# Splitting one wait into two: which half of a moving tile each TensorE product waits for

**Profile.** One profiled execution on the slowest core, in us unless ns is written; L12 is line 12 of the kernel. 1 busy time (PEld: TensorE's weight loads), 2 busy tenths in 40 slices (PEclk: granted clock), 3 DMA queues, 4 the chain that ended last, 5 costly groups with the idle time before them and its releaser, 6 DMA issues.

```text
span 2106.9 us, 41520 instructions
## 1 busy us (share of the span) xinstructions
PE 2078.0 (99%) x13482; PEld 1975.4 (94%) x13482; DVE 1617.3 (77%) x2678; ACT 1184.3 (56%) x2082; POOL 415.4 (20%) x306
## 2 busy tenths in 40 slices
PE   8999999999999999999999999999999999999997
PEld 6888888889989999999999999999999999999997
DVE  6555566666766986888788899888878887777776
ACT  5343455445555555555777777555555555655554
POOL 0000000000000000000666676333322322111110
PEclk9999999999999999999999999999999999999998
DMA  7765554445556456666777777888989897888884
GB/s 245 236 193 183 182 175 157 154 141 186 190 187 233 164 170 219 209 214 230 249 253 252 250 247 242 310 320 318 347 301 331 311 332 260 293 294 290 289 289 152
DMA packets 141089, 505.50 MB, mean 240 GB/s; under 512 B 16159, under 2 KB 19103, under 8 KB 140631
## 3 DMA queue, kind: packets, MB, share of 16 engines
q1 hardware_dynamic: 116072, 414.42, 58.3%
q0 software_dynamic: 24768, 90.19, 12.3%
q10 hardware_dynamic: 174, 0.05, 0.0%
HBM read 500.36 MB, written 4.24 MB: 239 GB/s over the span
## 4 chain that ended last, share of the span: by engine, by line
PE 95%; DVE 3%; issue 1%; DMA 1%; ACT 0%; DVEq 0%; SPq 0%; ACTq 0%
PE ps L1679 35%; PE ps L1686 19%; PE ps L1962 19%; PE ps L1966 11%; PE ps L1708 5%; PE ps L1944 2%; DVE lo L1047 1%; PE ps L1787 1%; PE ps L1805 1%; PE ps L1796 0%; DMA raw<-w_down 0%; DMA x_t<-x_t 0%; DVE score_b L1355 0%; DVE idx_now L1357 0%; DVE top_now L1361 0%
## 5 line engine op out<-in xcount | busy, mean ns | idle before, releaser
L1047 DVE TENSOR_TENSOR lo<-raw,hi 128x1024 fp32r<-128x1024 f32 x760 | 925.7, 1225 | 353.5 <-PE ps L1686 200.3
L637 ACT CAST hi<-raw 128x1024 fp32r<-128x1024 f32 x760 | 791.3, 1047 | 295.8 <-DMA raw<-w_down 229.8
L1679 PE MATMUL ps<-move_u,hi 128*128 128x428 f32 x2048 | 435.1, 360 | 0.0
L1962 PE MATMUL ps<-act_now,hi 128*128 128x428 f32 x2048 | 427.6, 359 | 1.7 <-DVE x L1628 1.2
L1962 PEld LDWEIGHTS ps<-act_now,hi 128*128 128x128 f32 x2048 | 377.7, 190 | 14.3 <-DVE x L1628 2.5
L1679 PE MATMUL ps<-move,hi 128*128 128x512 f32 x1536 | 379.3, 395 | 9.7 <-ACT hi L637 9.7
L1679 PEld LDWEIGHTS ps<-move_u,hi 128*128 128x128 f32 x2048 | 371.5, 189 | 11.0
L1679 PEld LDWEIGHTS ps<-move,hi 128*128 128x128 f32 x1536 | 281.5, 189 | 63.2 <-issue 9.7
L645 ACT COPY upper<-ps 128x214 f32<-128x214 f32 (+1 forms) x224 | 79.0, 353 | 440.6 <-PE ps L1679 440.1
L1966 PEld LDWEIGHTS ps<-act_now,lo 128*128 128x128 f32 x2048 | 251.4, 192 | 2.7 <-issue 0.9
L1686 PEld LDWEIGHTS ps<-move_u,lo 128*128 128x128 f32 x2048 | 248.4, 191 | 3.9 <-DVE lo L1047 1.8
(11 more groups left out here) (210 smaller groups left out, 1658.5 us busy)
## 6 DMA issues: line engine op xcount, KB each, us to landing
raw<-w_u SPq DMA_DIRECT2D x256, 512.0 KB, 4.2
raw<-w_down SPq DMA_DIRECT2D x256, 512.0 KB, 5.9
raw<-w_qk SPq DMA_DIRECT2D x68, 512.0 KB, 4.3
raw<-w_gate SPq DMA_DIRECT2D x64, 512.0 KB, 3.8
raw<-w_out SPq DMA_DIRECT2D x32, 512.0 KB, 4.0
raw<-w_pq SPq DMA_DIRECT2D x32, 512.0 KB, 3.4
raw<-w_v SPq DMA_DIRECT2D x28, 512.0 KB, 4.2
raw<-w_o SPq DMA_DIRECT2D x24, 512.0 KB, 4.3
```

Source lines behind the costliest of these rows:

```text
L637: nc.scalar.copy(hi[slot][:], raw[slot][:]).then_inc(hi_ready, 1)
L1047: nc.vector.tensor_tensor(lo[s % LOS][:], raw[s % RAW][:], hi[s % RAW][:].bitcast(F32), ALU.subtract).then_inc(lo_ready, 1)
L1679: ins = nc.tensor.matmul(ps[bank][:, 0:2 * w], hi[slot][:, col:col + P], m, start=begins, stop=ends)
L1962: return nc.tensor.matmul(ps[d][:, 0:2 * TD], hi[s % RAW][:, d * P:(d + 1) * P], act_now[s % ACTS][:], start=begins, stop=ends)
```

**Timings so far.**

| what | value |
|---|---|
| time, median of 3 runs | 2111.24 us (2110.08 to 2111.83) |
| the profiled execution, its time and its span | 2108.71 us, 2106.9 us |
| TensorE matmul busy | 2078.0 us, 99% |
| TensorE weight load busy | 1975.4 us, 94% |
| VectorE, ScalarE, GpSimd busy | 77%, 56%, 20% |
| share of TensorE in the chain that ended last | 95% |
| first matmul starts at | 9.74 us |
| granted TensorE clock, mean of the span | 0.996 |

**Task.**

```python
h = rms_norm(x, norm_mix_g[layer])
proj = jnp.einsum('bsd,de->bse', h, w_in[layer])
...
merged = jax.nn.sigmoid(ga) * ya + jax.nn.sigmoid(gb) * yb
x = x + merged @ w_out[layer]
h = rms_norm(x, norm_ffn_g[layer])
x = x + peer_ffn(h, ...)
```

**Modification.** In the first body of both projections, a high product now waits (`there`) for the low half of its tile, in even and odd chunks alike, and a low product of an odd chunk waits (`there_high`) for the high half of its tile alone. Before, the odd chunk's low products waited for the low half, and the highs behind them waited for no tile. The odd chunk's highs so gain eight waits in each of the two bodies, and the body's second odd chunk gains eight waits that were met long before.

```diff
-            def products(c, slot, lslot, items, last, there=None, w=T):
+            def products(c, slot, lslot, items, last, there=None, there_high=None, w=T):
                 def highs():
                     for n, (bank, col, m, begins, ends) in enumerate(items):
-                        if there and not last:
+                        if there:
                             there(n)
                         ins = nc.tensor.matmul(ps[bank][:, 0:2 * w], hi[slot][:, col:col + P], m, start=begins, stop=ends)
                 def lows():
                     for n, (bank, col, m, begins, ends) in enumerate(items):
-                        if there and last:
-                            there(n)
+                        if there_high and last:
+                            there_high(n)
...
+            def x_hi_there(n):
+
+                pe.wait_ge(x_hi, 8 + n + 1)
...
-            body("qk", 0, there=x_there)
+            body("qk", 0, there=x_there, there_high=x_hi_there)
...
+            def merged_hi_there(n):
+
+                pe.wait_ge(merged_hi, 8 + n + 1)
-            body("out", 0, there=merged_there)
+            body("out", 0, there=merged_there, there_high=merged_hi_there)
```

More of the change, by code:

```diff
@@ L1711, in added, with body @@
                 ins.then_inc(chunk_used, 1)
-            def body(name, it, src=move, after=None, before=None, there=None, how=products):
+            def body(name, it, src=move, after=None, before=None, there=None, there_high=None, how=products):
                 c0, b0 = CHUNK0[name], BLOCK0[name]
                 wide = {"w": TD} if name == "u" else {}
+                if there_high:
+                    wide["there_high"] = there_high
                 src = move_u if name == "u" else src
```

**Predicted.** The prediction took TensorE to bound the kernel almost everywhere, but not where the change acts. Gains of 1.4 us in the first projection and 0.9 in the output projection made 2.3 us, giving 2108.9 us, range 2107.4 to 2110.9.

**Outcome.** The edit hardly moved the run time (-0.15%).

| | before | after |
|---|---|---|
| median of 18 runs each | 2109.0 us (2104.74 to 2112.07) | 2106.02 us (2103.68 to 2110.84) |
| ratio, 95% interval | | 0.9985 (0.9979 to 0.9991) |
| profiled execution, time and span | 2108.71 us, 2106.9 us | 2107.09 us, 2105.3 us |

The kernel is faster by 0.15%; of 2109.0 us that is 3.2 us, interval 1.9 to 4.4; the two medians stand 2.98 us apart.

What follows compares the result with a forecast made beforehand.

Steps and rivals of the forecast that it cites:

- The base: Whole kernel: a gain of 2.3 us, 0.11%, taken from 2111.24 us, giving 2108.9 us.
- The first projection's lead: Kernel start: chunk 1's lows no longer wait for VectorE's low halves; highs behind them end 1.8 us sooner.
- Where part of that lead goes: Chunk 5: VectorE's `lo` has 1.2 us of slack; of the lead 1.2 to 1.6 us stay, say 1.4.
- The output projection: Output projection: TensorE's 0.89 us stand for the last tile's low half disappears, 0.9 us gained.
- The added waits: Both projections: the added waits are met already when reached and should cost nothing.
- Both gains reach the end: Behind both places TensorE has hardly a wait, so 1.4 + 0.9 = 2.3 us should reach the end.

Runs made afterwards that it cites:

- the first four experiments: Against the kernel before: first projection alone, ratio 1.0002; output projection alone, 0.9998; all waits but no earlier start, 0.9999; the changed kernel again, 0.9989.

**Why the prediction missed on the time and not on the gain.**

The main cause of the measured 3.2 us (1.9 to 4.4): TensorE starts low products as soon as the high half they read is made, where they had waited for VectorE's low half as well. That takes 1.42 us out of the first projection's start and 1.14 us out of the output projection's, 2.56 us together; a second trace of the changed kernel has 1.44 and 1.14. With one place changed alone, only that place became shorter, by 1.44 or 1.45 us and by 1.14 us; with every added wait but no earlier start, neither did.

**The base: missed, and this is the step that put the time outside the range.** The forecast took its gain of 2.3 us from 2111.24 us, the median of three runs, and gave 2108.9 us within 2107.4 to 2110.9. Measured were 2106.02. Over 18 runs the kernel before had a median of 2109.0, 2.24 us lower, and single runs from 2104.74 to 2112.07. Three runs between 2110.08 and 2111.83 looked tight and weren't the middle; the profiled execution, at 2108.71 us, already lay below all three. From 2109.0 the same gain comes to 2106.7 us, and 2106.02 is another 0.7 us less. A range of 3.5 us round a base known from three runs was too narrow.

**The first projection's lead: right.** The odd chunk's highs were to start 1.8 us sooner; they did by 1.76, and by 1.78 or 1.79 in the other traces with this part. (The forecast's own two times, 17.5 and 19.4 us, lie 1.9 apart and not 1.8.)

**Where part of that lead goes: right in size, in part by luck.** 0.4 us were to be lost at chunk 5, the first odd chunk of the second body, where VectorE adds up the squares of the norm. The lead fell from 1.76 to 1.42 us, but nearly all of it sooner. Some 0.08 us went at the highs behind the odd chunk's lows: the forecast had each low half made in time, and TensorE's weight load stood 0.21 us for the last one. Some 0.23 us went two chunks sooner than forecast: the lows of chunk 3 waited for their `lo`, whose cast on ScalarE stood behind two squares of `x` (2.00 us). The slack at chunk 5 was indeed nearly gone, with `lo` done 0.05 us before its use, but little of the lead was left to lose there.

**The output projection: mis-sized, 0.9 forecast, 1.14 measured.** The forecast took the 0.89 us of idle time that the timeline states. That counts from the modelled end of the matmul before. In that stage a low product starts every 0.12 us while its record lasts 0.28, so the idle time leaves out 0.16 us in which the next product could have run; and the one behind the stop held up the next by 0.23 us (582.67 - 582.44) and not 0.12, another 0.11 us. From start to start the sixteen lows took 582.67 - 579.60 = 3.07 us before and 579.37 - 577.46 = 1.91 after, 1.16 us less. The Trainium skill, in "TensorE: Matmul & The Clock Gate", section "Part 2: What happens when you issue a matmul", says that the drain of one matmul overlaps the fill of the next, so that the distance of two starts is shorter than the time of one. The trace agrees, as far as its modelled ends go: 0.12 against 0.28 us.

**The added waits: right but for one.** They were to be met when reached and to cost nothing. The kernel with all of them and no earlier start had the distances of the kernel before to 0.01 us. With the earlier start the last of them in the first projection was not yet met, which is the 0.08 us above.

**Both gains reach the end: shown as far as the down projection, left open behind it.** From the first matmul to the down projection the changed kernel took 1440.53 and 1440.57 us, the one before 1443.04 and 1443.70. Behind that point the traces scatter by more than the gain. The whole change is faster at the end, in both comparisons (0.9985 and 0.9989); for each part alone the medians (1.0002 and 0.9998 for the first projection, 0.9998 for the output projection) can't tell a gain of 1.4 or 1.1 us from none, and multiplied they come to 1.0000 or 0.9996, above the whole. The excess of 3.2 over 2.56 us lies inside the interval of 1.9 to 4.4; whether it is more than chance is open.

**What to carry to other kernels.**

Where an operand is made in halves, let each product wait for the half it reads, and put the waits on the products behind it; a wait that is met when it is reached cost nothing here. A wait that falls between short matmuls hides in their busy time: in the first projection no idle time of the matmuls stood in the rows, as the records of the waiting products were longer (0.38 us, where 0.28 is usual, at starts 0.39 us apart), and 1.76 us were to be had. Measure such a place from start to start, and a gain of a thousandth by distances inside the trace, with the kernel before profiled twice, and not by the median of a few runs.

The next two fences show how to see such a hidden wait: busy time by stretch (stretch, us, then busy us of PE, PEld, DVE, ACT, POOL, granted clock, DMA share, GB/s), for the low products in question. The kernel before:

```profile
13.30:17.50 4.20, 4.01 (x18) 2.50 (x17) 4.20 (x10) 4.20 (x9) 0.00 (x0) 1.00 0.97 305
```

The kernel after:

```profile
12.50:15.00 2.50, 2.47 (x17) 2.05 (x16) 2.50 (x6) 2.50 (x7) 0.00 (x0) 1.00 1.09 332
```

Matmuls look busy for 95% of the stretch before (4.01 of 4.20 us), weight loads for 60%; after, 99% and 82%. The Trainium skill, in "Perfetto Trace Analysis", section "Identifying the Most-Contended Engine", warns that the busy share of matmuls does not measure well how near TensorE is to its limit, and names the busy share of the weight loads as one of two better measures. These rows agree.

**What the runs showed of the hardware.**

Executions of one kernel differed most behind the start of the down projection, for three reasons that the traces show and do not explain. First the pace: in its second half the same sixteen high products took 3.27 us or 3.30 us at a granted clock of 1.00. Of the eight traces two kept to 3.30; the others went from one to the other on the way, that of the kernel before only at 2066 us. TensorE's timeline of the kernel before:

```profile
1774.76 3.71 PE L1962 MATMUL ps<-act_now,hi 128*128 128x428 f32 x10 [0.16 <-DVE x L1628]
...
1788.31 3.27 PE L1962 MATMUL ps<-act_now,hi 128*128 128x428 f32 x16
...
1793.19 3.27 PE L1962 MATMUL ps<-act_now,hi 128*128 128x428 f32 x16
```

And of the same kernel profiled again:

```profile
1789.51 3.30 PE L1962 MATMUL ps<-act_now,hi 128*128 128x428 f32 x16
...
1794.43 3.30 PE L1962 MATMUL ps<-act_now,hi 128*128 128x428 f32 x16
```

Two chunks take 1793.19 - 1788.31 = 4.88 us in one and 4.92 in the other. Over 200 us that comes to 1.6 us by estimate, as much as one part of the change is worth.

Second the clock at the start of that half. TensorE had just taken single products that waited for VectorE's sums (L1628), and the granted clock was 0.66 from 1774 to 1779 us in the kernel before, where the ten products of the first row above took 3.71 us. With the first projection alone changed it was 1.00, and the same ten took 2.34:

```profile
1771.92 2.34 PE L1974 MATMUL ps<-act_now,hi 128*128 128x428 f32 x10 [0.15 <-DVE x L1628]
```

The granted clock fell there (rows of 0.66 to 0.86) in both traces of the kernel before and both of the changed kernel, and in none of the other four; with so few that may be chance.

Third the clock near the end, which fell from its level of 2.4 GHz to that of 1.2, sooner in some executions than in others. Busy time of 2090 to 2096 us, first the kernel before:

```profile
2090.00:2096.00 6.00, 4.74 (x37) 4.53 (x36) 3.39 (x13) 3.52 (x10) 0.00 (x0) 0.96 0.00 0
```

Then the changed kernel's second trace:

```profile
2090.00:2096.00 6.00, 6.00 (x27) 5.88 (x26) 2.45 (x7) 1.85 (x5) 0.00 (x0) 0.50 0.00 0
```

At 0.50 TensorE did 27 matmuls in six busy microseconds; at 0.96 it had done 37 in 4.74. In both traces, and in the other six, it had just stood 0.68 us for VectorE's last sums. From its restart there to the first matmul behind the final norm it took 9.26 or 9.27 us in six traces, 12.42 in the changed kernel's second, and 11.73 in one of the two with the first projection alone changed: the sooner fall cost 3.16 and 2.46 us.

Of the 33 runs of the kernel before that stood beside the first four experiments, the ten with a mean granted clock of 0.995 had a median of 2111.89 us, the thirteen with 0.997 one of 2108.33. The 23 on the other chip do not bear that out: the five with 0.995 had a median of 2108.21, the ten with 0.997 one of 2108.45. So the mean clock alone does not tell a slow execution from a fast one.
